# Expert kernel of an encoder layer: the sample's choices and gates at earlier tiles, and the down pass's first loads, products and banks placed beside the last tiles of the up pass

## The edit

Choices are turned at tiles 13, 26, 39 and 52, gates are spread at tiles 53 to 116, and eleven plain tiles follow. `choose` adds one row of the prompt in each gap where it added two (40 rows fewer), and 18 rows (`LAST_ROWS`) are added after the last gate batch, ahead of the down pass. So 311 of the 512 rows are done when the down pass begins, where it was 333 (125 before the choices, then 80 or 40, then 128, then 18). The down pass's first four loads of gelu outputs and first two of the gate matrix are issued after tile 119. ScalarE splits the first tile of `v` and of the product before the gelu of tile 127. TensorE starts the down pass in the banks of token groups 1, 2, 3 and waits for the last gelu only before group 0, whose banks the up pass uses.

```diff
-CHOICE_AT = [16, 31, 46, 61]
-GATES_AT = 62
+CHOICE_AT = [13, 26, 39, 52]
+GATES_AT = 53
...
-GAP_ROWS, GAPS = 2, 10
-BATCH_ROWS = 2
+GAP_ROWS, GAPS = 1, 10
+BATCH_ROWS, LAST_ROWS = 2, 18
...
-ROWS_GATES = ROWS_CHOICE + GATE_BATCHES * BATCH_ROWS
+ROWS_GATES = ROWS_CHOICE + GATE_BATCHES * BATCH_ROWS + LAST_ROWS
+FIRST_LOADS_AT = GATES_AT + GATE_BATCHES + 2
...
                         store_act(s, n)
-                    for n in range(DEEP):
-                        load_act(n)
-                    sp.wait_ge(hot_used, 2 + GATE_BATCHES)
-                    sp.wait_ge(g_stored, 16 * PIECES)
-                    for group in range(2):
-                        load_g(group)
+                        if n == FIRST_LOADS_AT:
+                            for first in range(DEEP):
+                                load_act(first)
+                            sp.wait_ge(hot_used, 2 + GATE_BATCHES)
+                            sp.wait_ge(g_stored, 16 * PIECES)
+                            for group in range(2):
+                                load_g(group)
...
+                def split_v(n):
+                    act.wait_ge(v_in[n % DEEP], 16 * (n // DEEP + 1))
+                    if n < 2:
+                        act.wait_ge(w_used, made(mu + EXPERT_TILES - 2 + n))
+                    else:
+                        act.wait_ge(down_done, n - 1)
+                    act.activation(w_hi[:, n % 2, :], u_raw[:, n % DEEP, :], ACT.Copy).then_inc(v_hi_made, 1)
+                    act.wait_ge(ga_made, n + 1)
+                    act.activation(a_hi[:, n % 2, :], ga[:, n % 2, :], ACT.Copy).then_inc(a_hi_made, 1)
+
                 prompt_norms = 0
                 for n in range(EXPERT_TILES):
                     if n + 1 < EXPERT_TILES:
                         split_u(n + 1)
+                    if n == EXPERT_TILES - 1:
+                        split_v(0)
                     gelu(n)
...
                 for n in range(EXPERT_TILES):
-                    act.wait_ge(v_in[n % DEEP], 16 * (n // DEEP + 1))
-                    if n < 2:
-                        act.wait_ge(w_used, made(mu + EXPERT_TILES - 2 + n))
-                    else:
-                        act.wait_ge(down_done, n - 1)
-                    act.activation(w_hi[:, n % 2, :], u_raw[:, n % DEEP, :], ACT.Copy).then_inc(v_hi_made, 1)
-                    act.wait_ge(ga_made, n + 1)
-                    act.activation(a_hi[:, n % 2, :], ga[:, n % 2, :], ACT.Copy).then_inc(a_hi_made, 1)
+                    if n:
+                        split_v(n)
...
                 if batch + 2 < GATE_BATCHES:
                     spread_batch(batch + 2)
+            add_rows(LAST_ROWS)
...
-            pe.wait_ge(act_made, 2 + 2 * EXPERT_TILES)
             pe.wait_ge(g_copied, 4 + 2 * GATE_BATCHES)
...
                 for o in range(OUTS):
-                    tt, half = (o // 2, o % 2) if last else (o % NT, o // NT)
+                    tt, half = (o // 2, o % 2) if last else ((o + 1) % NT, o // NT)
+                    if first and tt == 0:
+                        pe.wait_ge(act_made, 2 + 2 * EXPERT_TILES)
```

More of the change, by code:

```diff
@@ L131, in rows_at_batch @@
     return ROWS_CHOICE + BATCH_ROWS * max(0, batch - 1)
-assert SEQS == 2 and EXPERT_TILES - GATES_AT - GATE_BATCHES == 2 and EXPERT_TILES % DEEP == 0
+assert SEQS == 2 and FIRST_LOADS_AT < EXPERT_TILES and EXPERT_TILES % DEEP == 0
 def nth_norm(s, which):
```

## What the kernel has to compute

```python
def peer(x, w_q, keys, u, v):             # x: 512 x 1024, in chunks of 128 tokens
    def chunk(xc):
        qh = (xc @ w_q).reshape(C, PEER_HEADS, 2, PEER_KEY_DIM)
        sc = jnp.einsum('chpd,hpnd->chpn', qh, keys)
        s1, i1 = lax.top_k(sc[:, :, 0], PEER_TOPK)
        s2, i2 = lax.top_k(sc[:, :, 1], PEER_TOPK)
        cand = (s1[..., :, None] + s2[..., None, :]).reshape(C, PEER_HEADS, 256)
        cidx = (i1[..., :, None] * PEER_NKEYS + i2[..., None, :]).reshape(C, PEER_HEADS, 256)
        fs, fi = lax.top_k(cand, PEER_TOPK)
        eidx = jnp.take_along_axis(cidx, fi, axis=-1)
        gate = jax.nn.softmax(fs, axis=-1)
        act = jax.nn.gelu(jnp.einsum('cd,chkd->chk', xc, u[eidx]), approximate=False)
        return jnp.einsum('chk,chkd->cd', gate * act, v[eidx])

x = layer_norm(ALPHA * x + merged @ w_out, ln1_g, ln1_b)      # ahead of it: Fourier and window attention branches
cm = peer(x, pq, pkeys, pu, pv)
ple = jax.nn.sigmoid(x @ ple_wg) * (p @ ple_wp)
y = layer_norm(ALPHA * x + cm + ple, ln2_g, ln2_b)            # for x_prompt and for x_sample
```

## Baseline

| | before |
|---|---|
| median of 3 runs | 3344.78 us |
| profiled execution, its time | 3343.24 us |
| its span | 3341.4 us |
| TensorE busy | 3201.5 us (96%) |
| VectorE busy | 1972.5 us (59%) |
| ScalarE busy | 1020.2 us (31%) |
| GpSimd busy | 1902.3 us (57%) |
| HBM traffic | 295 GB/s over the span |

### One profiled run, no edit

The page is one execution under the profiler, slowest core; times in us unless marked ns, Lnnn a source line. Parts: engine busy times, 40 slices in busy tenths (PEclk is TensorE's granted clock), DMA queues, the critical chain, the costliest instruction groups (busy, mean ns, idle before and its releaser), DMA issues.

```text
span 3341.4 us, 40521 instructions
## 1 busy us (share of the span) xinstructions
PE 3201.5 (96%) x14740; PEld 2632.6 (79%) x14740; DVE 1972.5 (59%) x3363; ACT 1020.2 (31%) x1427; POOL 1902.3 (57%) x1430
## 2 busy tenths in 40 slices
PE   7999899999999999999899999999999799999996
PEld 6677787888888887578778888788888688888885
DVE  3521314995100003755658999788887578877777
ACT  2432222333322222510103333344444233232231
POOL 3034344655544445467466656577777487778861
PEclk9999899999999999999899999999999899999998
DMA  6268677877777778399789999899999999999994
GB/s 235 102 207 273 225 238 289 252 241 244 240 240 244 240 248 336 117 365 359 268 298 385 372 376 373 293 392 392 402 404 393 318 325 330 332 326 330 330 334 163
DMA packets 322538, 988.38 MB, mean 296 GB/s; under 512 B 46896, under 2 KB 80176, under 8 KB 310960
## 3 DMA queue, kind: packets, MB, share of 16 engines
q1 hardware_dynamic: 231088, 712.99, 60.6%
q0 software_dynamic: 91264, 272.96, 22.7%
HBM read 737.28 MB, written 248.51 MB: 295 GB/s over the span
## 4 chain that ended last, share of the span: by engine, by line
PE 72%; issue 13%; POOL 6%; DVE 4%; DMA 3%; DVEq 1%; ACT 0%; SPq 0%; POOLq 0%; ACTq 0%
PE ps L1255 22%; PE ps L1257 22%; PE ps L1256 22%; POOL w_lo L778 4%; PE ps L1542 3%; POOL u_lo L778 1%; DVE acc L916 1%; DMA pair<-pair_dram 1%; PE ps L1374 1%; DMA pair_dram<-w_lo 0%; PE ps L1416 0%; PE ps L1460 0%; PE ps L1359 0%; DMA g_in<-g_dram 0%; DMA g_dram<-g_tile 0%
## 5 line engine op out<-in xcount | busy, mean ns | idle before, releaser
L829 POOL DMA_INDIRECT v_row<-in_v_rows,row_i x512 | 712.8, 1392 | 525.7 <-DVE acc L916 422.6
L1255 PE MATMUL ps<-xt_hi,w_hi 128*128 128x512 f32 (+1 forms) x2424 | 990.0, 408 | 17.8 <-ACT sig_p L688 5.3
L1256 PE MATMUL ps<-xt_lo,w_hi 128*128 128x512 f32 (+1 forms) x2424 | 941.4, 388 | 0.0
L1257 PE MATMUL ps<-xt_hi,u_lo 128*128 128x512 f32 x2048 | 801.8, 392 | 0.0
L916 DVE SCALAR_TENSOR_TENSOR acc<-v_row,share,acc 128x1024 f32<-128x1024 f32 x512 | 658.0, 1285 | 174.6 <-DMA v_row<-in_v_rows,row_i 133.7
L812 POOL DMA_INDIRECT value<-act_dram,value_i x512 | 644.6, 1259 | 166.2 <-issue 155.8
L778 POOL TENSOR_TENSOR u_lo<-u_raw,w_hi 128x512 fp32r<-128x512 f32 x256 | 359.3, 1425 | 347.0 <-ACT w_hi L675 339.3
L1255 PEld LDWEIGHTS ps<-xt_hi,w_hi 128*128 128x128 f32 x2424 | 460.3, 190 | 97.2 <-issue 10.6
L1256 PEld LDWEIGHTS ps<-xt_lo,w_hi 128*128 128x128 f32 x2424 | 460.3, 190 | 70.9 <-issue 0.2
L694 ACT ACTIVATE act_t<-ps 128x512 f32<-128x512 f32 x256 | 153.2, 599 | 979.9 <-PE ps L1257 979.9
L1257 PEld LDWEIGHTS ps<-xt_hi,u_lo 128*128 128x128 f32 x2048 | 385.5, 188 | 81.9
(11 more groups left out here) (210 smaller groups left out, 4116.0 us busy)
## 6 DMA issues: line engine op xcount, KB each, us to landing
u_raw<-in_u_t SPq DMA_DIRECT2D x256, 512.0 KB, 6.7
pair<-pair_dram SPq DMA_DIRECT2D x69, 1024.0 KB, 7.6
lo_dram<-u_lo SPq DMA_DIRECT2D x128, 512.0 KB, 5.3
act_dram<-act_t SPq DMA_DIRECT2D x256, 256.0 KB, 5.1
u_lo<-lo_dram SPq DMA_DIRECT2D x128, 512.0 KB, 8.1
u_raw<-in_v_rows SPq DMA_DIRECT2D x128, 512.0 KB, 6.1
w_raw<-in_weights SPq DMA_DIRECT2D x69, 512.0 KB, 5.0
pair_dram<-w_hi SPq DMA_DIRECT2D x69, 512.0 KB, 5.7
```

The costliest lines, as they stand in the source:

```text
L829: pool.indirect_dma_start(out=v_row[:, i % ROWS_DEEP, :], out_offset=None, in_=v_rows, in_offset=bass.IndirectOffsetOnAxis(ap=row_i[:, tt, ...
L1255: pe.matmul(where, lh, rh, start=first, stop=False)
L1256: pe.matmul(where, lh, rl, start=False, stop=False)
L1257: return pe.matmul(where, ll, rh, start=False, stop=last)
```

## A guess before measuring

The prediction took TensorE to bound the kernel around the change. It summed -19 us between the passes and +13 us in the down pass to about -6 us, giving 3338 us, with a range of 3324 to 3354 us.

## Timing with the edit

About level: a run takes 0.49% more time than it did.

| | before | changed |
|---|---|---|
| median of 10 runs | 3344.07 us | 3360.63 us |
| range | 3338.87 to 3355.06 us | 3357.26 to 3366.13 us |
| ratio | | 1.0049 (95%: 1.0038 to 1.0061) |
| span of the profiled execution | 3341.4 us | 3361.9 us |

What follows compares the result with a forecast made beforehand.

Steps and rivals of the forecast that it cites:

- TensorE's wait of 17.8 us ahead of the down pass: Between the passes: store and load of the gate matrix hidden beside eleven plain tiles, whole wait gone; 19 us with restart.
- the slow restart: Where TensorE starts again after the wait, at 1.2 GHz: about 1.4 us more, expected to go.
- GpSimd needs 3.5 to 3.6 us a row: Down pass: at 1.57 rows a tile GpSimd is given 3.46 us a row; TensorE waits about 12 to 15 us.
- the 10 us that it took to be absorbed: Down pass: four row buffers and double-buffered tiles absorb about 10 us once, of 25 us over 183 rows.
- the choices keep up with tiles 13 to 52: Up pass: each choice loses ten row additions of about 1.3 us, so the choices were expected to keep up.
- the gates' start costs what it did: Start of the gates in the up pass: expected to cost the same as before the change.
- The forecast of the other side: Down pass: VectorE's denser work stretches GpSimd's fetches to 3.75 us a row; 43 us lost, ending at 3369 us; slower 0.18.

## Looking back

### Why the prediction was wrong

The main cause of the slower time: the change puts the prompt's last 18 row fetches and 5 MB of early loads, issued in one burst, beside the same eleven plain tiles, and the DMA engines, at about 400 GB/s, can't carry both beside the tiles' own loads. TensorE runs out of tiles, 24.2 us in one piece. Beyond the tiles themselves the stretch between gates and down pass took 18.1 us before and 31.6 us with the change. With the 18 rows moved out of it, into the down pass, it was 7.6 us; with the rows kept and the loads in small pieces, one or two a tile, 14.5 us; with both edits 0.2 us. With the rows kept and the loads put back behind the last tile it was 21.4 us. Either of the first two edits takes away more than half of the 31.6 us, so the loss is the two together. The rows delay the tile loads: these land in 20.4 us with rows and burst or with the rows alone, in 11.8 us with the burst alone and in 9.1 us without rows or burst. The burst then blocks their queue for 26 us (11 us without the rows).

Point by point:

- The prediction had TensorE's wait of 17.8 us ahead of the down pass go, and the slow restart with it, 19 us in all, because store and loads would be hidden beside eleven plain tiles, some 60 us. This is the step that failed. The wait was removed and came back larger, 24.2 us, ahead of one of the last plain tiles, and with it the slow restart. The prediction asked whether there was time enough to hide the transfers and not whether the DMA engines had room for them. The trace of the kernel before showed how full they were, in the last 20 us of its gate tiles, at a DMA share of 1.02 and 406 GB/s (the last two figures; over its last eleven gate tiles it is 1.01 and 392 GB/s):

```profile
2570.00:2590.00 20.00, 20.00 (x110) 17.11 (x109) 11.47 (x10) 8.55 (x11) 15.22 (x13) 1.00 1.02 406
```

- A sum would have been possible: eleven tiles of 1.25 MB, 18 rows of 0.5 MB, 5 MB of loads and 2 MB of the last store, less 2 MB of low parts that no later tile needs, are some 28 MB of 1024 x 1024 bytes, or 29 million bytes. In 60 us that asks for some 490 GB/s. From 2546 to 2614 us, with rows and early loads, the changed kernel's DMA engines moved 366 to 418 GB/s. With the rows kept and the loads in pieces they were busy from end to end of this stretch, moved 30.46 million bytes at 406 GB/s, and took 75 us for it.
- Who loses in such a crowd could be read as well. The tile loads share SyncE's in-order queue with the burst, while the rows come through GpSimd's own: side by side in the changed kernel, rows of 512 KB landed in 7.9 us, tile loads of 512 KB in 20.4 us. The Trainium skill, page "DMA: Bandwidth & Descriptors", section "Queues, rings and completion order", says that each DMA engine goes round between the queue rows that have work, a packet at a time. The trace agrees as far as shares of time show it: the gathers' queue, with at most four rows under way, took 44.3% of the engines' time beside a backlog of SyncE's. The same page, section "Issuing engines are not separate DMA queues", says that transfers started by different engines run on the same 16 DMA engines and interleave. The trace agrees: with the 18 row fetches taken out, a tile load behind the same burst landed in 11.8 us instead of 20.4 us.
- The prediction said that GpSimd needs 3.5 to 3.6 us a row, so that at 1.57 rows a tile TensorE would lose about 13 us in the down pass. It lost 1.0 us; the pass took 697.2 us against 697.5 us. The mechanism is real and the size was wrong. The sum went by the larger figure, 3.6 us; the 3.52 us that its own rows give would have made 11 us over 183 rows, nearly all of it inside the 10 us that it took to be absorbed. And I took the limit from an engine that was not at it: before, its calls took 1.51 and 1.49 us in the mean with 1.40 rows a tile. The changed kernel has 1.57 rows a tile and asks for one in 3.46 us. There GpSimd fetched 115 rows in the 400 us from 2760 us, 3.48 us a row, and waited 0.3 us for VectorE. So it was at its limit, but short by only 0.02 us a row, some 4 us over 183 rows, which never showed in TensorE's time beyond that 1.0 us:

```profile
L837 POOL DMA_INDIRECT v_row<-in_v_rows,row_i x58 | 82.3, 1418 | 17.7 <-issue 17.4 <-DVE acc L924 0.3
L837 POOL DMA_INDIRECT v_row<-in_v_rows,row_i x57 | 80.3, 1409 | 17.4 <-issue 17.4
```

With the 18 rows moved into the down pass, 1.71 rows a tile, its calls took 1.37 and 1.38 us and it did a row in 3.40 us, where one in 3.18 us was asked for; the pass grew to 736.0 us. Why the calls shorten under load isn't shown.

- That the choices keep up with tiles 13 to 52, and that the gates' start costs what it did, was right. Nine tiles fewer shortened the way to the gates by 48.3 us of 49.0, and the wait at the first gate was 5.0 us in both.
- The forecast of the other side named GpSimd's limit and a longer down pass. The time did end on that side, for another reason. The two misses also hid each other in part: the stretch between the passes was forecast at -19 us and came out at +13.5 us, the down pass at +13 us and came out at -0.3 us.

The change therefore had 18 us to win, and neither place that was tried for the 18 rows was free: beside the plain tiles they starve the tiles' loads, in the down pass they exceed GpSimd. Other places, such as the gaps of the choices, from which the change had taken 40 rows, were not tried. With the rows kept and the loads in pieces the kernel took 3340.86 us, level with the kernel before (ratio 1.0000, 0.9987 to 1.0012).

### What to carry to other kernels

When a wait on a transfer is to be hidden beside other work, add up the bytes of that stretch, its own loads, what runs in the background and what moves in, and hold the sum against the GB/s that the busiest window shows; where the DMA share already stands at 1.0, as it did here, don't count a transfer as hidden for free. Loads that move ahead of a stream in the same in-order queue should go in pieces no larger than the stream's own, a few a tile: here that was worth 19.8 us by the medians (size and spacing were changed together, and how much each gave isn't shown). And don't take an engine's limit from its busy time while it still waits: its calls may shorten once it is pressed.

### What was not expected of the hardware

- Issuing is not free when loads are backed up. Two loads of 2 MB held SyncE for 4.78 us in the kernel before, behind the last tile, for 8.79 us among the tiles' loads without the rows, and for 17.67 us with the rows running.
- GpSimd's indirect DMA calls for rows took 1.51 to 1.57 us in the mean at 1.40 rows a tile, 1.41 and 1.42 us at 1.57, and 1.37 us at 1.71, in the same pass with the same VectorE work a tile beside the rows (though at 1.71 rows a tile itself took 5.75 us and not 5.45 us).
